# Five Strassen groups in the projection, nine filler chunks spread by columns over the attention

## The diff under test

One group of 512 columns becomes five, so the chunks that are left of bg, cg and xc go from ten to two, and the filler of the attention from 17 chunks to 9. The chunk at which the stage after the attention begins is the same one. The filler is no longer two chunks for each pair of heads: its pieces are dealt to the steps so that TensorE's columns per step come out as even as they can. The loop over pairs of heads is written out. The tiles of the turned rows have two sets of slots that alternate, so ScalarE writes a row pair while the one before it is still being multiplied. On TensorE the turn of a row now comes ahead of the multiplication by the values, which moves to the end of the step; ScalarE takes the high half of a turned row first in a step, and the addition of the two halves of an output block comes one step later.

```diff
         W_V2 = seg(io["w_in_2"], 0, 2048, 4, wide=2)
-        BCX_GROUPS = 1
+        BCX_GROUPS = 5
+        FILL_CHUNKS = 9
         W_BCX2 = seg(io["w_in_2"], 0, 3072 + 512 * BCX_GROUPS, 12 - 2 * BCX_GROUPS)
...
-            TAIL = 2 * (STEPS + 2)
-
-            def tail_step(x):
-                return next(n for n in range(STEPS + 2) if 8 * KB * (2 * n + 2) // TAIL >= KB * (x + 1))
+            FILLED = 4 * (fill_chunks - 1)
+            PARTS = 2 * (STEPS * pairs + 2)
+
+            def row_cols(step):
+
+                if not 0 <= step < STEPS * pairs:
+                    return 0
+                return P * (min(back, step % 8) + 1)
+
+            def own_cols(step):
+
+                values = 2 * (row_cols(step - 2) + P) * 2 if step % 2 and step >= 3 else 0
+                return 2 * row_cols(step + 2) + 2 * row_cols(step - 1) + values
+
+            FILL_COLS = 3 * 512 * FILLED * KB
+            even = (FILL_COLS + sum(own_cols(n) for n in range(PARTS // 2))) // (PARTS // 2)
+            spare_cols = [max(even - own_cols(n), 512) for n in range(PARTS // 2)]
+
+            def filled_to(part):
+
+                return FILLED * KB * sum(spare_cols[:part // 2]) // sum(spare_cols) + (
+                    FILLED * KB * sum(spare_cols[:part // 2 + 1]) // sum(spare_cols)
+                    - FILLED * KB * sum(spare_cols[:part // 2]) // sum(spare_cols)) * (part % 2) // 2
+
+            def last_step(x):
+
+                return next(n for n in range(PARTS // 2) if filled_to(2 * n + 2) >= KB * (x + 1))
+
+            OUT_AT = {0: -1, **{last_step(x) + 1: x for x in range(FILLED)}}
+            STORE_AT = {n + 1: x for n, x in OUT_AT.items()}
...
                 prob = sb(mem, "prob_2", [P, 4, wmax])
-                pt_hi = sb(mem, "pt_hi_2", [P, nslot, 256], F32R)
-                pt_lo = sb(mem, "pt_lo_2", [P, nslot, 256], F32R)
+                pt_hi = sb(mem, "pt_hi_2", [P, 2 * nslot, 256], F32R)
+                pt_lo = sb(mem, "pt_lo_2", [P, 2 * nslot, 256], F32R)
                 o_tmp = sb(mem, "o_tmp_2", [HD, 256])
...
 
-                feed(block, w_start, 2 * pairs + 1, lambda j: (mm_h, j * 4 + 4))
+                feed(block, w_start, fill_chunks, lambda j: (mm_h, j * 4 + 4))
                 bias_parts = [(0, HD, 0, wmax - HD), (HD, P, HD, wmax)]
 
...
 
-                def pair_loop(eng, body):
-
-
-                    body(0, True, False)
-                    with eng.Fori(0, pairs - 2) as j:
-                        body(j + 1, False, False)
-                    body(pairs - 1, False, True)
+                def pair_loop(body):
+
+                    for i in range(pairs):
...
 
                     k0, k1 = window(m % 8)
-                    sl = k0 - (2 * ((m % 8) // 2) - back)
+                    sl = k0 - (2 * ((m % 8) // 2) - back) + nslot * (m // 2 % 2)
...
 
                     def body(i, first, last):
                         for n in range(STEPS + 2 if last else STEPS):
-                            product_part(i, n, 0, last)
+                            product_part(i, n, 0)
                             if first and n == 0:
                                 scores(0, 1, 0)
-                            if n % 2 and not (first and n < 2):
-                                values(i, n - 2)
                             if n <= STEPS and not (first and n < 1):
                                 turn(i, n - 1)
-                            product_part(i, n, 1, last)
+                            product_part(i, n, 1)
                             if n + 2 < STEPS or not last:
                                 if (n + 2) % 8 in (0, 4):
                                     pe.wait_ge(lo_r, i * 4 + (2 * ((n + 2) // 8) + (n + 2) % 8 // 4 + 2))
                                 scores(i, n + 2, (n + 2) // 8 % 2)
+                            if n % 2 and not (first and n < 2):
+                                values(i, n - 2)
                             if n % 8 in (1, 4) and not (last and n >= 8):
                                 round_(i * 2 + (n // 8 + 1), n % 8 // 4)
-                    pair_loop(pe, body)
+                    pair_loop(body)
...
 
                     exps(0, 0)
+
+                    def out_half(i, m):
+                        act.wait_ge(valued, i * 8 + (m // 2 + 2))
+                        act.wait_ge(o_done, i * 8 + (m // 2 + 1))
+                        nc.scalar.activation(o_tmp[:, :], ps[HD:P, O_BANK, 0:256], ACT.Copy).then_inc(o_half, 1)
 
                     def body(i, first, last):
                         for n in range(STEPS + 2 if last else STEPS):
@@ -2528,31 +2558,24 @@
                                     m = n - 1
                                     act.wait_ge(turned, i * STEPS + (m + 1))
 
-                                    act.wait_ge(valued, i * 8 + (m // 2 + 1))
+                                    if i * 8 + m // 2 > 1:
+                                        act.wait_ge(valued, i * 8 + m // 2)
                                     for sl, cnt, bank, cols in pt_groups(m):
                                         ins = nc.scalar.activation(pt_hi[:, sl:sl + cnt, cols],
                                                                    ps[:, bank, 0:cnt * P].rearrange("p (j n) -> p j n", n=P),
                                                                    ACT.Copy)
                                     ins.then_inc(hi_p, 1)
 
+                            high()
+                            if n % 2 == 0 and not (first and n < 4):
+                                out_half(i, n - 3)
                             if n + 1 < STEPS or not last:
                                 exps(i, n + 1)
-                            if last and n >= 2:
-                                for x in range(8):
-                                    if n == tail_step(x) + 2:
-                                        product_store(i, x)
-                                    if n == tail_step(x) + 1:
-                                        product_out(i, x)
-                            elif n % 2 == 0:
-                                product_out(i, n // 2 - 1)
-                            else:
-                                product_store(i, n // 2 - 1)
-                            high()
-                            if n % 2 and not (first and n < 2):
-                                m = n - 2
-                                act.wait_ge(valued, i * 8 + (m // 2 + 2))
-                                act.wait_ge(o_done, i * 8 + (m // 2 + 1))
-                                nc.scalar.activation(o_tmp[:, :], ps[HD:P, O_BANK, 0:256], ACT.Copy).then_inc(o_half, 1)
+                            step = STEPS * i + n
+                            if step in STORE_AT:
+                                product_store(STORE_AT[step])
...
                             low()
-                            if n % 2 and not (first and n < 2):
-                                m = n - 2
-                                h, g = m % STEPS // 8, (m % 8) // 2
-                                dve.wait_ge(o_half, i * 8 + (m // 2 + 1))
-                                pair = i + (m // STEPS)
-                                out_rows = res[h * HD:(h + 1) * HD, bass.ds(pair, 1), g * 256:(g + 1) * 256]
-                                nc.vector.tensor_tensor(out_rows.rearrange("p a n -> p (a n)"), ps[0:HD, O_BANK, 0:256],
-                                                        o_tmp[:, :], ALU.add).then_inc(o_done, 1)
+                            if n % 2 == 0 and not (first and n < 4):
+                                out_sum(i, n - 3)
                             if n < STEPS and not (last and n >= 8):
...
-            feat_stored, banks_read = phase_attention(8, qkv2, 0, 1024, 2048, 4, ext2, (io["q_norm_g_2"], io["k_norm_g_2"]), W_BCX2, feat2[512 * BCX_GROUPS:, :],
+            feat_stored, banks_read = phase_attention(8, qkv2, 0, 1024, 2048, 4, ext2, (io["q_norm_g_2"], io["k_norm_g_2"]), W_BCX2, FILL_CHUNKS, feat2[512 * BCX_GROUPS:, :],
                             banks_read, ready_first, ready_rest)
-            opened, banks_read = phase_merge(W_GATE + 5 + 2 * BCX_GROUPS, feat_stored, banks_read)
+            opened, banks_read = phase_merge(W_BCX2 + FILL_CHUNKS, feat_stored, banks_read)
             u_mem = ctx.enter_context(ExitStack())
```

More of the change, by code:

```diff
@@ L2249, in phase_qkv, with phase_attention @@
                     [store_q[0, 1].at(32), store_q[1, 1].at(32), b_store[0].at(16 * NG), b_store[1].at(16 * NG)])
-        def phase_attention(pairs, src, q_col, k_col, v_col, back, ext, norm_gains, w_start, dst, banks_read, ready_first, ready_rest):
+        def phase_attention(pairs, src, q_col, k_col, v_col, back, ext, norm_gains, w_start, fill_chunks, dst, banks_read, ready_first, ready_rest):
             nslot = back + 2
@@ L2262, in phase_attention @@
             EARLY = 4
-            TAIL = 2 * (STEPS + 2)
-            def tail_step(x):
```

(90 more changed lines are left out.)

## The computation

```python
h = rms_norm(x, norm1_g)                                  # 1024 tokens x 1024
proj = jnp.einsum('bsd,de->bse', h, w_in)                 # 6144 columns
q, k, v, bg, cg, xc = jnp.split(proj, [1024, 2048, 3072, 4096, 5120], axis=-1)
# 16 heads of 64; a chunk of 64 tokens attends to itself and the 8 chunks before it
q = rms_norm(q.reshape(b, nc, 64, 16, 64), q_norm_g)      # k likewise
scores = einsum('bnqhd,bnkhd->bnhqk', q, chunk_band(k)) * 64 ** -0.5 + bias
y_attn = einsum('bnhqk,bnkhd->bnqhd', softmax(masked scores), chunk_band(v))
y_conv = bg * (conv_b + sum(conv_w[j] * shifted(cg * xc, j) for j in range(3)))
gates = jax.nn.sigmoid(h @ w_gate + b_gate)               # 2048 columns
merged = g_attn * (y_attn @ w_attn_proj) + g_conv * (y_conv @ w_conv_proj)
x = x + merged @ w_out
u = jnp.square(jax.nn.relu(rms_norm(x, norm2_g) @ w_up))
x = x + u @ w_down
```

## Where the time went without the edit

| | before |
|---|---|
| median of three runs | 2171.82 us |
| the profiled execution | 2173.93 us, span 2172.1 us |
| TensorE matmul, busy | 2145.6 us (99%) |
| VectorE, busy | 1472.0 us (68%) |
| ScalarE, busy | 949.6 us (44%) |
| GpSimd, busy | 998.3 us (46%) |
| granted clock of TensorE | 0.998 |

### Its profile

How to read it: one execution, slowest core, us unless ns; L and a number is a source line. 1 busy time by engine, 2 the same in 40 slices (tenths; PEclk the granted TensorE clock), 3 DMA queues, 4 the chain that set the end, 5 groups by cost and what they waited for, 6 DMA issues and landing times.

```text
span 2172.1 us, 29103 instructions
## 1 busy us (share of the span) xinstructions
PE 2145.6 (99%) x10450; PEld 1788.2 (82%) x10450; DVE 1472.0 (68%) x2585; ACT 949.6 (44%) x1696; POOL 998.3 (46%) x701
## 2 busy tenths in 40 slices
PE   8999999999998999999999999999999999999999
PEld 8888888888887888888888888788878887888887
DVE  7776775265874666666666658543776777898886
ACT  5555425343342555555555531212555454433332
POOL 3232465454644131322223147457466565556564
PEclk9999999999999999999999999999999999999999
DMA  7320124332226332323333256315143545826433
GB/s 231 105 76 21 45 91 152 126 117 97 87 88 176 89 108 69 112 72 104 88 93 88 69 195 241 107 49 194 49 154 140 171 146 185 319 93 228 150 122 115
DMA packets 198606, 269.34 MB, mean 124 GB/s; under 512 B 58136, under 2 KB 116280, under 8 KB 198368
## 3 DMA queue, kind: packets, MB, share of 16 engines
q1 hardware_dynamic: 124880, 201.38, 27.5%
q10 hardware_dynamic: 73616, 66.49, 10.0%
HBM read 191.23 MB, written 85.00 MB: 127 GB/s over the span
## 4 chain that ended last, share of the span: by engine, by line
PE 76%; DVE 9%; ACT 5%; DMA 4%; issue 4%; POOL 1%; ACTq 1%; DVEq 0%; SPq 0%; POOLq 0%
PE ps L204 64%; PE ps L2379 3%; DMA w_raw<-in_w_up_dram 2%; PE ps L2354 2%; PE ps L2366 2%; DVE res L3476 1%; DVE mlp_acc L3476 1%; PE ps L776 1%; DMA u_parts<-res 1%; PE ps L751 1%; PE ps L762 1%; DVE k_lo L2599 1%; ACT w_hi L3323 1%; DVE a_lo L446 1%; DVE mlp_acc L3464 1%
## 5 line engine op out<-in xcount | busy, mean ns | idle before, releaser
L204 PE MATMUL ps<-a_hi,w_hi 128*128 128x512 f32 x1376 | 536.9, 407 | 7.4 <-DVE res L2149 5.1
L159 POOL TENSOR_TENSOR w_hi<-w_raw,zero 128x512 fp32r<-128x512 f32 x172 | 203.5, 1214 | 735.6 <-PE ps L204 604.9
L204 PE MATMUL ps<-a_hi,w_lo 128*128 128x512 f32 x1376 | 516.6, 392 | 0.0
L204 PE MATMUL ps<-a_lo,w_hi 128*128 128x512 f32 x1376 | 514.0, 390 | 0.0
L204 PE MATMUL ps<-w_hi,a_hi 128*128 128x512 f32 (+1 forms) x960 | 368.5, 384 | 4.1 <-POOL w_lo L672 2.2
L204 PE MATMUL ps<-w_hi,a_lo 128*128 128x512 f32 (+1 forms) x960 | 367.1, 382 | 0.0
L204 PE MATMUL ps<-w_lo,a_hi 128*128 128x512 f32 (+1 forms) x960 | 366.8, 382 | 0.0
L204 PEld LDWEIGHTS ps<-a_hi,w_lo 128*128 128x128 f32 x1376 | 258.4, 188 | 57.7
L204 PEld LDWEIGHTS ps<-a_hi,w_hi 128*128 128x128 f32 x1376 | 258.8, 188 | 50.8 <-POOL w_lo L1923 5.5
L204 PEld LDWEIGHTS ps<-a_lo,w_hi 128*128 128x128 f32 x1376 | 259.8, 189 | 40.8
L164 POOL TENSOR_TENSOR w_lo<-w_raw,w_hi 128x512 fp32r<-128x512 f32 x172 | 243.4, 1446 | 3.4
(11 more groups left out here) (307 smaller groups left out, 3929.9 us busy)
## 6 DMA issues: line engine op xcount, KB each, us to landing
mlp_part<-u_parts SPq DMA_DIRECT2D x26, 1024.0 KB, 7.9
w_raw<-in_w_in_dram SPq DMA_DIRECT2D x24, 1024.0 KB, 5.3
feat_fm<-stage ACTq DMA_DIRECT2D x68, 256.0 KB, 2.1
u_parts<-mlp_acc SPq DMA_DIRECT2D x28, 512.0 KB, 2.8
u_parts<-res SPq DMA_DIRECT2D x28, 512.0 KB, 2.8
conv_in<-feat_fm ACTq DMA_DIRECT2D x24, 512.0 KB, 5.5
res<-in_x_dram SPq DMA_DIRECT2D x16, 512.0 KB, 6.4
w_raw<-in_w_out_dram SPq DMA_DIRECT2D x8, 1024.0 KB, 5.1
```

The costliest lines, as they stand in the source:

```text
L159: hi = nc.gpsimd.tensor_tensor(w_hi[slot][:, k:k + 2, :], w_raw[:, k:k + 2, :], zero[:, 0:1].unsqueeze(2).to_broadcast([P, 2, CW]), ALU.add)
L204: last = nc.tensor.matmul(out_of(o), lhs, rhs(o), start=first and n == 0, stop=final and n == 2)
```

## Timing with the edit

Slower: a run takes 2.1% more time than it did.

The changed kernel takes 2218.79 us (median of four runs, 2217.17 to 2221.71), the kernel before beside it 2171.77 us. The ratio is 1.0214, with a 95% interval of 1.0201 to 1.0227: 47 us slower. I had forecast 2164 us, with 2146 to 2190 us as the range.

A forecast was written before the change was run, and what follows sets the result against it. TensorE was taken to bound both changed stretches, the projection stage and the attention. From 2172 us, minus 22 for fewer passes, minus 5 at the groups' end, plus 19 lost in the attention gives 2164 us, 8 in 10 between 2146 and 2190.

The forecast's parts named there:

- TensorE bounds both stretches: Projection stage and attention: TensorE sets the time; before, it was busy 261.36 of 262.00 and 293.76 of 296.00 us of the attention.
- 22 us from 96 fewer passes, 153 us into the projection stage, 5 us back at its end: Four more groups save 96 passes, 22 us; the projection stage grows 153 us; 5 us of waits at its end go.
- The attention at 383 us, plus 19 us lost: Attention falls from 558 to about 383 us, plus 1 to 1.5 us lost per head in 16 heads, some 19 us.
- about a step of tolerance: In the attention, two sets of slots and turns ahead of the values let work run about a step late.
- 5% as slack: In the attention, VectorE keeps 363 us of work within TensorE's 383 us, which leaves 5% slack.
- The waits of before are room of a slower loop and mostly vanish: Attention: VectorE's 149 us of waits for ScalarE's high halves and ScalarE's 223.5 us for VectorE mostly vanish, not entirely.
- Part of the loss at the loads of the heads: Attention: part of the some 19 us lost falls at head loads, whose time from issue to use shrinks.
- The strongest way to the other side: Attention: VectorE, at 95% and chained through ScalarE and TensorE, loses 3 us per head, 48 us, giving 2193 us.

## Afterwards

### Why the prediction was wrong

The main cause: a block of VectorE's instructions for the next head holds up TensorE's scores, because the attention's steps became too short to cover it. The steps are filled up with filler, matmuls of the projection that have nothing to do with the attention. With eight chunks of filler gone, a step has about 2.95 us of work for TensorE in place of 4.3 us (383 and 558 us over 130 steps). Twice per head VectorE computes low halves of the next head's queries and keys in a block of three instructions, 2.27 us. By the durations in the trace after, a wide row gives VectorE another 2.4 us of its own in the same step (0.82 for the largest score, 0.16 and 0.55 to normalize, 0.89 for the low half), so by this estimate a step with a block needs some 4.7 us of it. The block stands in VectorE's queue ahead of the next largest score, and TensorE's next scores wait for that: 46.1 us in the whole attention (0.6 us in the kernel before), 44.2 of them right behind these blocks. With the block's instructions cut to 32 of 512 columns that wait was 3.9 us, and the kernel took 2167.99 us in place of 2218.79. So VectorE's work in these blocks costs 51 us at this amount of filler, more than the 47 us by which the change is slower. With the same three instructions spread over three steps and none left out, it took 2195.56 us: 23 of the 51 us came back by that, the other 28 only when most of the block's work was left out.

**TensorE bounds both stretches.** True of the kernel before. After the change it holds for the groups, which ran 187.00 of 187.00 us, but not for the attention, where TensorE was busy 397.80 of 458.00 us.

**22 us from 96 fewer passes, 153 us into the projection stage, 5 us back at its end.** Right: the sum says that the attention starts 153 - 5 = 148 us later, and its first score came 147.8 us later. The 0.228 us for a pass holds too (820 matmuls in 187.00 us). At the end of the one group of before, TensorE's matmuls had waited 5.1 us for additions on VectorE and its weight loads 5.5 us for GpSimd; after the change neither wait is there.

**The attention at 383 us, plus 19 us lost.** This is the step that failed. It took 457.9 us, so the loss is 75 us, nearly four times what I had put down: 60 us of TensorE standing still, and 15 us by which its busy time (397.80 us) is above the 383. I had named the right place (the splitting of queries, keys and values on VectorE, in the steps with wide rows) and priced it at 1 to 1.5 us per head. It is 75 / 16 = 4.7 us per head, 2.9 us of it in the recorded waits of the scores' matmuls alone (46.1 / 16). The reasoning behind the price was wrong twice. First, I took "about a step of tolerance" from the second set of slots for the turned rows and from turning a row ahead of the multiplication by values. These relax the path from the turned row to the values; the path from largest score to next scores has one pair of banks and gets none of that tolerance. Second, I compared totals, 363 us of VectorE in 383 us, and read 5% as slack. The total was not the limit: VectorE was busy only 346.50 of 458.00 us afterwards. With three groups and thirteen chunks, where the attention took 496.4 us and VectorE was busy 353 of them, the kernel still took 2178.89 us and had 22 us of such waits. What counted was whether each single block fits into the steps around it.

**The waits of before are room of a slower loop and mostly vanish.** Half right. ScalarE's wait for VectorE's largest score fell from 223.5 to 45.4 us, VectorE's for ScalarE's high halves only from 149.0 to 80.5 us. The latter lies in a loop: a turn on TensorE, the high half on ScalarE, the low half on VectorE, the next turn. That this is why it stayed is my reading; no run varied it. With the block made short the attention was still 408.2 us, so about 25 of the 75 us are not the block's. TensorE stood still for 19 of these 25 us (11.4 us in recorded waits of the turns for the low half, 3.9 in those of the scores), and its busy time was 6 to 7 us above the 383. What part the loop has in that is open; ScalarE's own block for a turned head (2.06 us) was not varied.

**Part of the loss at the loads of the heads.** It isn't there. In the attention of the changed kernel no matmul waited for them, and one weight load waited 0.3 us.

**The strongest way to the other side** was that VectorE, 95% full and chained through the other two engines, loses 3 us per head, which gives 2193 us. It had the right engine and direction, but a full VectorE as the reason and too small a size: the loss was 4.7 us per head with VectorE 76% busy.

**What the second half of the change did.** The new order is no part of the loss. With one group and seventeen chunks as before, but the new order, the second set of slots and the levelling, the kernel took 2164.45 us, 7 us less than the kernel before. With five groups and nine chunks but the old order and one set of slots it took 2287.99 us, 69 us more than the changed kernel. Levelling the filler by columns gave 19 us (2237.48 us with equal pieces). What costs is the filler that was taken away: in the new order the time rose by 14 us from one group to three and by 40 us from three to five, while TensorE's work fell by 11 us each time.

The Trainium skill, "Perfetto Trace Analysis", section "Optimizing Scalar/DVE Operations", says: "If Scalar/Vector aren't saturated, but are causing bubbles on other engines, breaking up instructions may allow work to be completed sooner." The runs agree in kind: VectorE was busy 76% of the attention, and breaking up its block of three instructions (not the instructions themselves) over three steps gave 23 us.

### What to carry to other kernels

Matmuls that have nothing to do with an attention, dealt into its steps, are also the cover for the other engines' work. Before moving them elsewhere to save some, take the longest run of instructions on a helper engine (VectorE, ScalarE) between two things that TensorE waits for, and ask whether it fits into one step at the new length; the share of busy time over the stage does not answer that. Here the matmuls saved were worth 22 us, and the attention lost 75. An order that shows little at long steps (7 us, levelling included) can be worth much at short ones (69 us, of which 29 us were TensorE's own matmuls running longer at a lower granted clock), so each is to be judged at the step length it will run at.

### What the runs showed of the hardware that I had not expected

VectorE's scaling of a row took longer while GpSimd was at work. In the kernel before, the lines by shape say:

```profile
L2656 DVE TENSOR_SCALAR prob<-prob,st 128x640 f32<-128x640 f32 x64 | 35.4, 554 | 2.3
L2656 DVE TENSOR_SCALAR prob<-prob,st 128x256 f32<-128x256 f32 x16 | 17.9, 1116 | 0.6
L2656 DVE TENSOR_SCALAR prob<-prob,st 128x128 f32<-128x128 f32 x16 | 13.1, 817 | 0.6
```

The narrow rows take longer than the wide ones. They are the first two rows of a head, and there GpSimd was splitting a weight chunk; one example, VectorE and then GpSimd:

```profile
875.96 1.40 DVE L2656 TENSOR_SCALAR prob<-prob,st 128x256 f32<-128x256 f32 x1
```

```profile
874.65 5.11 POOL L164 TENSOR_TENSOR w_lo<-w_raw,w_hi 128x512 fp32r<-128x512 f32 x4
```

After the change, with half as many chunks and at other places, the same two shapes took 488 and 403 ns. The run with the filler in equal pieces shows it for one shape, 128x384: the 8 scalings beside which no GpSimd instruction ran took 420 to 421 ns each, the 8 that overlapped one took 524 to 1547 ns. The Trainium skill, "SBUF — State Buffer", section "Who interferes with whom", has VectorE's two-port instructions and GpSimd take turns at a shared pair of ports, each holding it for a whole instruction. These rows agree with that, though no run here varied it alone. It also bears on the prediction: all scalings of the attention together took 81 us before and 69 us after, which is 12 of the 17 us by which VectorE's work fell short of the 363 us that I had carried over.

TensorE's standing still also had a price in clock. In the attention of the changed kernel the granted clock was 1.00 up to 1150 us and then fell in single stretches. The first of them is the second row here, with TensorE busy for 3.46 of 6 us:

```profile
1144.00:1150.00 6.00, 5.42 (x35) 4.70 (x33) 4.79 (x14) 5.49 (x12) 0.00 (x0) 1.00 0.12 43
1150.00:1156.00 6.00, 3.46 (x18) 3.25 (x18) 5.22 (x17) 1.83 (x6) 0.00 (x0) 0.76 0.26 61
```

A mean of 0.76 is a mixture of the two levels, 1.2 and 2.4 GHz, within the stretch. From 1150 to 1304 us the mean was 0.96, so by my estimate (0.04 of 154 us) the clock explains some 6 of the 75 us. With equal pieces of filler the attention's mean was 0.96 and with the old order 0.92; TensorE stood still there for 70 and 99 us, and its matmuls, the same ones, kept it busy for 408 and 427 us. Idle time alone doesn't set it: with the block spread over three steps TensorE stood still for 44 us at 1.00.

Last, the part of the kernel behind the attention, in which nothing was changed, was 3 to 5 us shorter in all the new traces than in that of the kernel before. From about 1603 us on TensorE's matmuls waited 2.3 us in the changed kernel for weight splits on GpSimd, where they had waited 5.0 us before. Why is open.
